# A hybrid decoder trunk on eight cores: mLSTM states, three transposes and a few splits moved to other places

## The chip, the cores and the metric

The kernel runs on the eight cores of one Trainium2 chip. All cores run the same program on different data and exchange nothing. Each core has its own TensorE (PE), VectorE (DVE), ScalarE (ACT), GpSimd (POOL) and SyncE (SP); each engine works through its own list of instructions in order, and semaphores tie the lists together. The metric is the time of one execution on the device, in microseconds (us), which is that of the slowest core.

## The reference

One layer over 1024 tokens of width 1024. Everything starts from one normalised input:

```python
u = rmsnorm(h, norm_g[l])
z = jnp.einsum('bsd,de->bse', u, w_in[l])
...
y_rg = rglru(rg_x, ...) * jax.nn.silu(rg_gate)
y_fox = forgetting_attention(fq, fk, fv, ff, ...) * jax.nn.silu(f_gate)
y_ml = mlstm(mq, mk, mv, mi, mf, mo, ...) * jax.nn.silu(m_gate)
y = jnp.concatenate([y_rg, y_fox, y_ml], axis=-1)
h = h + jnp.einsum('bse,ed->bsd', y, w_out[l])
gate = jax.nn.sigmoid(jnp.einsum('bsd,de->bse', rmsnorm(h, ple_norm_g[l]), w_ple_gate[l]))
h = h + gate * jnp.einsum('bsp,pd->bsd', p[l], w_ple[l])
```

`rglru` is a causal convolution and a gated linear recurrence over 512 channels. `forgetting_attention` has 8 heads of 64, with normalised queries and keys and a decay from cumulated forget gates. `mlstm` has 4 heads of 128 with a 128 x 128 matrix state each; within a chunk of 128 tokens it works as attention, between chunks through the state, which is a weighted sum of outer products of keys and values.

## The kernel before

Each core makes the output of its own 128 tokens and needs all tokens before them, so every core projects eight blocks (units) of 128 tokens for keys, values and states; the last block is its own. For exactness each product of two float32 matrices is made of three matmuls: high part by high part, high by low, low by high. A weight chunk of 128 x 512 is loaded by SP (`main_raw`, `own_raw`, `late_raw`), ACT makes the rounded high part (`main_hi`, line 921; `late_hi`, line 1201), and DVE the remainder (`main_lo`, line 1283; `late_lo`, line 1674). POOL does both for the `own` chunks (lines 459 and 461). Three matmuls on one chunk (lines 473 to 475) are called a step here.

PE's list is an order written out by hand. Phase 0 makes the attention values; phases 1 to 4 are loops of 64 steps, step i being chunk i % 8 of unit i // 8. Phase 1 is the recurrence's input, phases 2 and 3 are keys and values of two mLSTM heads each, phase 4 the attention keys. Smaller jobs hang at step numbers (`extra`), and projections of the core's own tokens (`own(j)`) stand behind the steps that `OWN_AT` lists. After phase 4 comes a loop over `BESIDE`: 4 `own` steps and then 36 `tail` steps (gates, then the output projection), with the attention heads between them: scores, exponentials on ACT (`probabilities`), transposes of them in two halves (`probs_transposes(h, r)`), copies out of PSUM by ACT (`probs_out`, half 0) and DVE (half 1). At the end come transposes of the residual, the `ple` products and the gate's 16 steps.

Step 0 of a unit in phases 2 and 3 writes a PSUM bank that the unit two before it used, so `main` waits for that unit's keys to be copied out (`ml_keys`, line 1538, semaphore `s_mk`, after ACT's `ml_values`, line 1094):

```python
if g == 2:
    pe.wait_ge(*((s_zx, 7 + unit) if unit < 2 else (s_mk, unit - 1)))
elif g == 3:
    pe.wait_ge(s_mk, NB + unit - 1)
```

`state(q, b)` adds the product of unit b + 1's keys `kw` and values `vt` to the state of head pair q (line 763); it waits for the same copies, and its count `s_st` frees those two buffers for the unit two later. `own(8)`, the first query projection, stands behind step 7 of phase 2 and starts only when ACT has taken `tok` out of bank `pO` (`s_ot` at 1); `four_transposes` of `tok` waits for the same.

ACT, DVE and POOL follow lists that are written to match. In the loop behind phase 4, `HIGH_AT`, `LOW_AT`, `EARLY_AT` and `LATE_AT` give the loop index at which a tail or late chunk is split. `gate_parts` are two ACT passes over a bank of gates (lines 1069 and 1070).

Of the kernel before, what the change touches and what calls it, by code (L numbers as in the profile page):

```python
# [5 lines left out]
ALU = mybir.AluOpType  # L6
# [9 lines left out]
KD = D // P  # L16
HALF = 512
NB = S // P
OWN = NB - 1
# [9 lines left out]
FOX_H, FOX_D = 8, 64  # L29
# [28 lines left out]

TAIL_LAST = {3: 1, KD + 3: 2}

HIGH_AT = {0: (2,), 1: (3,), 3: (4,), 4: (5,), 5: (6,), 6: (7,), 8: (8, 9), 10: (10,), 11: (11, 12), **{n - 1: (n,) for n in range(13, N_TAIL)}}
LOW_AT = {0: (2,), 1: (3,), 3: (4,), 4: (5,), 7: (6,), 8: (7,), 9: (8,), 10: (9,), 12: (10, 11), **{n + 1: (n,) for n in range(12, 26)},
          27: (26, 27), 28: (28,), 29: (29, 30), 30: (31,), **{n - 1: (n,) for n in range(32, N_TAIL)}}

# [99 lines left out]
def hybrid(nc, io):  # L164
    ctx = ExitStack()
    with ctx:
# [276 lines left out]
        @block.gpsimd  # L443
        def _(g):

            g.memset(wg[:, :, 2 * NG:].bitcast(F32), 0.0).then_inc(s_wg, 1)
            g.wait_ge(s_wg, 1)
            g.wait_ge(l_wg, 16)
            g.tensor_copy(wg[:, :, 0:NG], wg_raw[:, :, :]).then_inc(s_wg, 1)
            g.wait_ge(s_wg, 2)  # L450
            g.tensor_tensor(wg[:, :, NG:2 * NG], wg_raw[:, :, :], wg[:, :, 0:NG], ALU.subtract).then_inc(s_wg, 1)

            for j in range(len(OWN_STEPS)):
                i = j % OWN_RING
                g.wait_ge(l_own[i], 16 * (j // OWN_RING + 1))
                if j == O_PLE:

                    g.wait_ge(s_sc, 2)
                g.tensor_copy(own_h[i][:, :], own_raw[i][:, :]).then_inc(s_oh, 1)  # L459
                g.wait_ge(s_oh, j + 1)  # L460
                g.tensor_tensor(own_l[i][:, :], own_raw[i][:, :], own_h[i][:, :], ALU.subtract).then_inc(s_osp, 1)  # L461
            for n in LOW_POOL:
                g.wait_ge(s_lh, n + 1)
                g.tensor_tensor(late_l[n][:, :], late_raw[n][:, :], late_h[n][:, :], ALU.subtract).then_inc(s_lsp, 1)  # L464

        @block.tensor
        def _(pe):
# [328 lines left out]
            def phase(g, blocks, extra):  # L796
# [15 lines left out]
                18: [lambda: rg_gates(0, 0)],  # L812
                20: [lambda: rg_gates(0, 1)],
                22: [lambda: gate_columns()],
                35: [lambda: gate_sums()],
                43: [lambda: gate_maxima()],
                50: [lambda: rg_gates(1, 0)],
                54: [lambda: rg_gates(1, 1)],
                58: [lambda: gate_spread()],
            })  # L820

            before = [OWN] + list(range(OWN))
            extra = {
                7: [lambda: four_transposes(tok, [(s_ot, 1), (s_eb, 1)], s_mqt)],
                16: [lambda: rg_gates(2, 0)],
                20: [lambda: rg_gates(2, 1)],
                14: [lambda: own_k_transposes(0, (s_tr, 1))],
# [3 lines left out]
                48: [lambda: rg_gates(3, 1)],  # L831
                46: [lambda: q_transposes()],
            }
            for b in range(OWN - 1):
                extra.setdefault(KD * (b + 2) + 6, []).append(lambda b=b: state(0, b))
            phase(2, before, extra)

            extra = {
                3: [lambda: state(0, OWN - 1)],
                7: [lambda: inter(0, (s_qs, 2))],  # L840
                15: [lambda: own_k_transposes(1, (s_md, 2))],
                18: [lambda: own_scores(1, (s_tr, 1))],
                23: [lambda: own_part(1, (s_oe, 2))],
            }
            for b in range(OWN - 1):
# [1 line left out]
            phase(3, before, extra)  # L847

            extra = {KD * (b + 1) + 7: [lambda b=b: k_transposes(b)] for b in range(NB - 1)}
            extra[3] = [lambda: state(1, OWN - 1)]  # L850
            extra[7] = [lambda: inter(1, (s_ins, 2))]
            phase(4, range(NB), extra)


# [53 lines left out]
        def _(act):  # L908
# [294 lines left out]
            for i in range(N_BESIDE):  # L1203
                if i in (24, 31):
                    r = i // 31
                    y_out((s_fo, 3 * r + 3), yh[1][:, 2 * r:2 * r + 2, :], fox_g[:, 2 * P * r:2 * P * (r + 1)])
                main_hi(*(N_MAIN + n for n in HIGH_AT.get(i, ())))
                if i in EARLY_AT:
                    late_hi(EARLY_AT[i])
                if i == 1:  # L1210
                    keys_out(NB - 1)
                if i == 2:
                    nc.scalar.preload_act_table_set("exp_and_others")
                if i == 7:
                    y_out((s_yt, 1), yh[2][:, :, :], pT[:, :])
                    probabilities(0)
                for h in range(FOX_H):
                    if i == PT1_AT[h] and h < FOX_H - 1:
                        probabilities(h + 1)
                    if i == PT0_AT[h]:  # L1220
                        probs_out(h)
                if i in (PT1_AT[3], PT1_AT[6] + 1):
                    fox_gate_out(i // (PT1_AT[3] + 1))
                if i == 9:
                    act.wait_ge(s_og, 2)
                    gate_parts((s_tu, 1), pA0, mg_t, fox_o)
                if i == 16:
                    act.wait_ge(s_og, 3)
                    gate_parts((s_tu, 2), pA1, fox_g, fox_o)
                if i == 15:  # L1230
                    y_out((s_yr, 1), yh[0][:, :, :], y_rg[:, :, :].rearrange("p e t -> p (e t)"))
                if i == 21:
                    for h in range(2):
                        act.dma_start(x_own[h][:, :], io["x"][OWN, :, half(h)]).then_inc(l_xo, 16)
                late_hi(*LATE_AT.get(i, ()))
# [28 lines left out]
        def _(dve):  # L1264
# [368 lines left out]
            for b in range(NB):  # L1633
                if b == 6:
                    dve.wait_ge(s_ot, 3)
                    stt(mg_t[:, :], mg_t[:, :], 1.0, pO[:, :], ALU.add, ALU.mult).then_inc(s_og, 1)
                    dve.wait_ge(s_og, 1)
                    stt(ml_og[:, :], ml_og[:, :], 1.0, mg_t[:, :], ALU.add, ALU.mult).then_inc(s_og, 1)
                normalise(b + 1, FOX_K_BANK[b], eps_r[:, b:b + 1])
                if b:  # L1640
                    keys_out(b - 1)
                if b == 2:
                    ml_sum(1)
                if b == 6:
                    ml_out(0)
                if b == NB - 1:
                    ml_out(1)
                if b == 6:
                    dve.wait_ge(s_pTh, 1)
                    v.tensor_tensor(pT_l[:, :, :], pT_raw[:, :, :], pT_h[:, :, :], ALU.subtract).then_inc(s_pTl, 1)  # L1650
                    main_lo(N_MAIN, N_MAIN + 1)
# [24 lines left out]
            for i in range(N_BESIDE):  # L1676
                if i == 1:
                    keys_out(NB - 1)
                for h in range(FOX_H):
                    if i == PT1_AT[h]:  # L1680
                        probs_out(h)
                    if i == SCORES_AT[h]:
                        maxima(h)
                if i == 8:
                    y_low(0, yl[2][:, :, :], pT[:, :], yh[2][:, :, :])
                if i == 10:
                    dve.wait_ge(s_ot, 5)
                    stt(mg_t[:, :], fox_o[:, :], 1.0, mg_t[:, :], ALU.add, ALU.mult).then_inc(s_og, 1)
                if i == 13:
                    y_flat = y_rg[:, :, :].rearrange("p c t -> p (c t)")  # L1690
                    dve.wait_ge(s_rgt, 1)
# [116 lines left out]
```

## Time and profile before

| | |
|---|---|
| median of 3 runs | 389.98 us (389.95 to 391.76) |
| the profiled execution | 390.45 us; its slowest core, core 3, has a span of 388.6 us |
| spans of the cores | 382.4 to 388.6 us |
| busy share on core 3 | PE 94%, DVE 55%, ACT 50%, POOL 23% |
| granted TensorE clock | 0.997 to 1.000 on all cores |

The span runs from a core's first to its last instruction. A wait is idle time of an engine just before an instruction, with the engine, tile and line that ended it. Times of single instructions are counted from the start of the span.

### The profile page before, as it was taken

The page shows a single profiled execution, that of the slowest core. Times are in us where ns is not written, and L with a number is a line of the kernel's source. Part 1 is how long each engine was busy: PE and PEld are TensorE (multiplying, and loading weights), DVE is VectorE, ACT ScalarE, POOL GpSimd, SP SyncE. Part 2 cuts the span into 40 slices and gives each one's busy share as a digit, 9 for nine tenths or more (in the row PEclk, how much of TensorE's full clock was granted, in tenths as well). Part 3 has the DMA queues.
Part 4 walks back from the last instruction along what each step waited for, and adds up shares of the span by engine and source line. Part 5 has one row for each costly group of instructions (what it writes and reads, how often), then busy time and mean ns, then how long its engine had stood idle before and what let it go on. Part 6 is the DMA issues. An engine that isn't in the chain of part 4 may idle for free. (4 is left out here: it accounts for less than half of the span.)

```text
span 388.6 us, 4803 instructions; the slowest of 8 cores (382.4 to 388.6 us)
## 1 busy us (share of the span) xinstructions
PE 365.4 (94%) x1749; PEld 285.3 (73%) x1749; DVE 215.3 (55%) x389; ACT 194.2 (50%) x344; POOL 91.0 (23%) x91
## 2 busy tenths in 40 slices
PE   1999999999999999999899999899999889999795
PEld 1888878768767777876687887688888555767684
DVE  2641593615897933974651103433326899768576
ACT  3654971445839536539610003315126786665575
POOL 0100177512000065700000000365680062000220
PEclk9999999999999999999999999999999999999999
DMA  6999983302021132100700006421344975354861
GB/s 174 319 254 265 316 263 93 96 32 57 22 54 29 52 83 56 55 3 0 216 2 0 0 2 168 126 90 54 110 121 99 284 214 130 88 166 131 224 185 54
DMA packets 24279, 45.51 MB, mean 117 GB/s; under 512 B 2816, under 2 KB 3648, under 8 KB 24256
## 3 DMA queue, kind: packets, MB, share of 16 engines
q1 hardware_dynamic: 23552, 44.53, 40.1%
q10 hardware_dynamic: 704, 0.69, 0.7%
q8 instruction: 14, 0.23, 0.3%
q14 instruction: 9, 0.07, 0.1%
HBM read 44.64 MB, written 0.52 MB: 116 GB/s over the span
## 5 line engine op out<-in xcount | busy, mean ns | idle before, releaser
L459 POOL CAST own_h<-own_raw 128x512 fp32r<-128x512 f32 x40 | 28.4, 709 | 218.2 <-DMA own_raw<-in_w_own 195.9
L473 PE MATMUL pA<-main_h,xh 128*128 128x512 f32 x188 | 78.4, 417 | 0.0
L475 PE MATMUL pA<-main_h,xl 128*128 128x512 f32 x188 | 73.6, 392 | 0.0
L474 PE MATMUL pA<-main_l,xh 128*128 128x512 f32 x188 | 73.3, 390 | 0.0
L1283 DVE TENSOR_TENSOR main_l<-main_raw,main_h 128x512 fp32r<-128x512 f32 x82 | 59.8, 762 | 10.9 <-ACT main_h L921 10.5
L461 POOL TENSOR_TENSOR own_l<-own_raw,own_h 128x512 fp32r<-128x512 f32 x40 | 56.1, 1402 | 3.2
L921 ACT ACTIVATE main_h<-main_raw 128x512 fp32r<-128x512 f32 x82 | 47.9, 623 | 10.6 <-DMA main_raw<-in_w_all 10.2
L475 PEld LDWEIGHTS pA<-main_h,xl 128*128 128x128 f32 x188 | 35.3, 188 | 7.9
L474 PEld LDWEIGHTS pA<-main_l,xh 128*128 128x128 f32 x188 | 35.4, 188 | 7.0 <-issue 1.0
L473 PEld LDWEIGHTS pA<-main_h,xh 128*128 128x128 f32 x188 | 35.3, 188 | 7.1 <-issue 1.0
L473 PE MATMUL pA<-xh,main_h 128*128 128x512 f32 x64 | 27.5, 429 | 0.0
L1538 DVE TENSOR_SCALAR kw<-pA,col_kw 128x128 f32<-128x128 f32 x28 | 8.5, 345 | 31.5 <-ACT vt L1094 31.5
L1300 DVE SCALAR_TENSOR_TENSOR xl<-xraw,prm,xh 128x512 fp32r<-128x512 f32 x16 | 11.9, 751 | 24.6 <-ACT xh L929 24.4
L475 PE MATMUL pA<-xh,main_l 128*128 128x512 f32 x64 | 25.0, 391 | 0.0
L474 PE MATMUL pA<-xl,main_h 128*128 128x512 f32 x64 | 24.9, 390 | 0.0
L1351 DVE SCALAR_TENSOR_TENSOR xc<-zx,prm,xc 128x512 f32<-128x512 f32 (+3 forms) x24 | 22.7, 951 | 2.5 <-ACT xc L971 1.8
L1503 DVE TENSOR_REDUCE hs<-sq 128x8 f32<-128x512 f32 x9 | 6.2, 684 | 29.2 <-ACT sq L1055 29.2
L1094 ACT ACTIVATE vt<-pA,stat 128x256 f32<-128x256 f32 x16 | 7.5, 471 | 28.6 <-PE pA L475 28.5
L929 ACT ACTIVATE xh<-xraw,prm 128x512 fp32r<-128x512 f32 x16 | 11.5, 724 | 18.4 <-DMA xraw<-in_xT 13.8
L464 POOL TENSOR_TENSOR late_l<-late_raw,late_h 128x512 fp32r<-128x512 f32 x4 | 5.2, 1309 | 46.5 <-ACT late_h L1201 46.5
L607 PE MATMUL pS<-xc,wad 128*128 128x512 f32 x32 | 15.1, 595 | 0.4 <-DVE xc L1351 0.4
L473 PEld LDWEIGHTS pA<-xh,main_h 128*128 128x128 f32 x64 | 12.0, 188 | 3.7 <-issue 1.5
(359 smaller groups left out, 710.2 us busy)
## 6 DMA issues: line engine op xcount, KB each, us to landing
main_raw<-in_w_all SPq DMA_DIRECT2D x40, 256.0 KB, 5.5
own_raw<-in_w_own SPq DMA_DIRECT2D x36, 256.0 KB, 2.7
main_raw<-in_w_out SPq DMA_DIRECT2D x24, 256.0 KB, 3.7
xraw<-in_xT SPq DMA_DIRECT2D x16, 256.0 KB, 8.9
xn<-in_x SPq DMA_DIRECT2D x8, 512.0 KB, 9.9
main_raw<-in_w_own SPq DMA_DIRECT2D x12, 256.0 KB, 6.0
late_raw<-in_w_gate SPq DMA_DIRECT2D x10, 256.0 KB, 7.7
main_raw<-in_w_gate SPq DMA_DIRECT2D x6, 256.0 KB, 10.1
```

Of the source, the lines that this page charges most:

```text
L459: g.tensor_copy(own_h[i][:, :], own_raw[i][:, :]).then_inc(s_oh, 1)
L461: g.tensor_tensor(own_l[i][:, :], own_raw[i][:, :], own_h[i][:, :], ALU.subtract).then_inc(s_osp, 1)
L473: mm(bank, st_h, mv_h, start=first, stop=False)
L474: mm(bank, st_h, mv_l, start=False, stop=False)
L475: return mm(bank, st_l, mv_h, start=False, stop=last)
L607: mm(pS[:, half(gate)], wad[:, gate, c, :], xc[c % 2][:, half(h)], start=True, stop=True).then_inc(s_rgp, 1)
L921: af(main_h[i][:, :], main_raw[i][:, :], ACT.Copy).then_inc(s_mh, 1)
L929: af(xh[:, k, half(h)], xraw[n][:, :], ACT.Identity, scale=prm[:, C_NG + k:C_NG + k + 1])\
L1283: v.tensor_tensor(main_l[i][:, :], main_raw[i][:, :], main_h[i][:, :], ALU.subtract).then_inc(s_msp, 1)
L1300: stt(xl[:, k, half(h)], xraw[n][:, :], prm[:, C_NG + k:C_NG + k + 1], xh[:, k, half(h)], ALU.mult, ALU.subtract).then_inc(s_xl, 1)
L1351: stt(xc[c % 2][:, lo:hi], zx[c % 3][:, lo - j:hi - j], prm[:, tap:tap + 1], xc[c % 2][:, lo:hi], ALU.mult, ALU.add).then_inc(s_cv, 1)
L1538: last = v.tensor_scalar(to[:, i, :], bank[:, i * CH:(i + 1) * CH], w, None, ALU.mult)
```

## The change

No instruction is added or removed; places change. On PE, `gate_sums`, `rg_gates(1, 1)` and `four_transposes` of phases 1 and 2 go back by one step. The states of head pair 0 go from step 6 of a unit to step 2 of the next one, the last two of them into phase 3; the last state of pair 1 goes from step 3 to step 6 of phase 4, and both `inter` jobs four and three steps back; two small jobs of phase 3 by one step. On ACT, the first `gate_parts` go from index 9 to 11 with the splits around them spread anew, and the split of the last tail chunk goes ahead of `late_hi(2)`. On DVE, the low parts of `pT` and of the first two tail chunks go from block 6 to block 5 of phase 4, and the gate product `mg_t` from index 10 to 12. On POOL, the split of the four `ple` chunks waits for the sixth scores instead of the second.

```diff
-HIGH_AT = {0: (2,), 1: (3,), 3: (4,), 4: (5,), 5: (6,), 6: (7,), 8: (8, 9), 10: (10,), 11: (11, 12), **{n - 1: (n,) for n in range(13, N_TAIL)}}
+HIGH_AT = {0: (2,), 1: (3,), 3: (4,), 4: (5,), 5: (6,), 6: (7,), 8: (8, 9), 9: (10,), 10: (11,), 12: (12, 13), **{n - 1: (n,) for n in range(14, N_TAIL - 1)}}
+HIGH_AT[N_TAIL - 3] += (N_TAIL - 1,)
...
-                    g.wait_ge(s_sc, 2)
+                    g.wait_ge(s_sc, FOX_H - 2)
...
-                35: [lambda: gate_sums()],
+                36: [lambda: gate_sums()],
...
-                54: [lambda: rg_gates(1, 1)],
+                55: [lambda: rg_gates(1, 1)],
...
-                7: [lambda: four_transposes(tok, [(s_ot, 1), (s_eb, 1)], s_mqt)],
+                8: [lambda: four_transposes(tok, [(s_ot, 1), (s_eb, 1)], s_mqt)],
...
-            for b in range(OWN - 1):
-                extra.setdefault(KD * (b + 2) + 6, []).append(lambda b=b: state(0, b))
+            for b in range(OWN - 2):
+                extra.setdefault(KD * (b + 3) + 2, []).append(lambda b=b: state(0, b))
...
-                3: [lambda: state(0, OWN - 1)],
-                7: [lambda: inter(0, (s_qs, 2))],
-                15: [lambda: own_k_transposes(1, (s_md, 2))],
-                18: [lambda: own_scores(1, (s_tr, 1))],
+                2: [lambda: state(0, OWN - 2)],
+                7: [lambda: state(0, OWN - 1)],
+                11: [lambda: inter(0, (s_qs, 2))],
+                16: [lambda: own_k_transposes(1, (s_md, 2))],
+                19: [lambda: own_scores(1, (s_tr, 1))],
...
-            extra[3] = [lambda: state(1, OWN - 1)]
-            extra[7] = [lambda: inter(1, (s_ins, 2))]
+            extra[6] = [lambda: state(1, OWN - 1)]
+            extra[10] = [lambda: inter(1, (s_ins, 2))]
...
-                if i == 9:
+                if i == 11:
                     act.wait_ge(s_og, 2)
                     gate_parts((s_tu, 1), pA0, mg_t, fox_o)
...
-                if b == 6:
+                if b == 5:
                     dve.wait_ge(s_pTh, 1)
```

Three places show it. The first is PE at the end of phase 2's first unit: `main_h_54` is step 7's chunk, `own_h_81` that of `own(8)`, `main_h_57` that of step 8. Before:

```order
L663 MATMUL pT<-cst,tok 128x128 x4
L473 MATMUL pA<-main_h_54,xh 128x512
L474 MATMUL pA<-main_l_64,xh 128x512
L475 MATMUL pA<-main_h_54,xl 128x512
L473 MATMUL pO<-own_h_81,xh 128x512
L474 MATMUL pO<-own_l_85,xh 128x512
L475 MATMUL pO<-own_h_81,xl 128x512
```

And now, on the same engine at the same place:

```order
L474 MATMUL pA<-main_h_54,xh 128x512
L475 MATMUL pA<-main_l_64,xh 128x512
L476 MATMUL pA<-main_h_54,xl 128x512
L474 MATMUL pO<-own_h_81,xh 128x512
L475 MATMUL pO<-own_l_85,xh 128x512
L476 MATMUL pO<-own_h_81,xl 128x512
L664 MATMUL pT<-cst,tok 128x128 x4
```

The transposes of `tok` now stand behind step 7 and behind `own(8)`.

The second place is PE where phase 2 ends: `kw_197` and `vt_199` are the buffers of unit 6, `main_h_53` and `main_h_54` the chunks of steps 62 and 63, `main_h_55` and `main_h_56` those of steps 0 and 1 of phase 3. Before:

```order
L763 MATMUL pCV<-vt_199,kw_197 128x130 x2
L473 MATMUL pA<-main_h_53,xh 128x512
L474 MATMUL pA<-main_l_63,xh 128x512
L475 MATMUL pA<-main_h_53,xl 128x512
L473 MATMUL pA<-main_h_54,xh 128x512
L474 MATMUL pA<-main_l_64,xh 128x512
L475 MATMUL pA<-main_h_54,xl 128x512
L473 MATMUL pA<-main_h_55,xh 128x512
L474 MATMUL pA<-main_l_65,xh 128x512
L475 MATMUL pA<-main_h_55,xl 128x512
L473 MATMUL pA<-main_h_56,xh 128x512
L474 MATMUL pA<-main_l_66,xh 128x512
```

And now, where the piece begins one row into step 62:

```order
L475 MATMUL pA<-main_l_63,xh 128x512
L476 MATMUL pA<-main_h_53,xl 128x512
L474 MATMUL pA<-main_h_54,xh 128x512
L475 MATMUL pA<-main_l_64,xh 128x512
L476 MATMUL pA<-main_h_54,xl 128x512
L474 MATMUL pA<-main_h_55,xh 128x512
L475 MATMUL pA<-main_l_65,xh 128x512
L476 MATMUL pA<-main_h_55,xl 128x512
L474 MATMUL pA<-main_h_56,xh 128x512
L475 MATMUL pA<-main_l_66,xh 128x512
L476 MATMUL pA<-main_h_56,xl 128x512
L764 MATMUL pCV<-vt_199,kw_197 128x130 x2
```

`state(0, 5)` went back by four steps and now stands behind steps 0 and 1 of phase 3.

The third place is ACT at indexes 9 to 12 of the loop behind phase 4: `main_h_51` to `main_h_54` are tail chunks 10 to 13, `probsT_171` is the first head's `probs_out`, `mg_t` and `fox_o` are `gate_parts`. Before:

```order
L1070 ACTIVATE fox_o<-pA,stat 128x512
L921 ACTIVATE main_h_51<-main_raw_71 128x512
L921 ACTIVATE main_h_52<-main_raw_72 128x512
L921 ACTIVATE main_h_53<-main_raw_73 128x512
L1107 ACTIVATE probsT_171<-pT 128x512
L921 ACTIVATE main_h_54<-main_raw_74 128x512
L1100 ACTIVATE probs,fox_den<-pCV,fox_max 128x1024
```

And now, on the same engine:

```order
L923 ACTIVATE main_h_52<-main_raw_72 128x512
L1109 ACTIVATE probsT_171<-pT 128x512
L1071 ACTIVATE mg_t<-pA,stat 128x512
L1072 ACTIVATE fox_o<-pA,stat 128x512
L923 ACTIVATE main_h_53<-main_raw_73 128x512
L923 ACTIVATE main_h_54<-main_raw_74 128x512
L1102 ACTIVATE probs,fox_den<-pCV,fox_max 128x1024
```

`probs_out` of the first head now stands ahead of both `gate_parts` and of one split.

## Rows read from the trace of the kernel before

**Rows 1.** The page: busy time of the engines, and the chain that ended last.
```profile
PE 365.4 (94%) x1749; PEld 285.3 (73%) x1749; DVE 215.3 (55%) x389; ACT 194.2 (50%) x344; POOL 91.0 (23%) x91
...
ACT main_h L921 1%; DVE ht L1733 0%; DVE th L1731 0%; ACT L1257 0%; ACT hT_h L1248 0%; ACT th L1260 0%; ACT th L1247 0%; ACT fin L1255 0%; ACT fin L1253 0%; DVEq L1730 0%
```

**Rows 2.** The view of the cores: span and mean granted clock of two.
```profile
core 3: 388.6 us, clock 0.998
core 7: 388.0 us, clock 1.000
```

**Rows 3.** Waits of PE on core 3: total us, times, longest us.
```profile
PE pCV L763 <- DVE kw L1538: 3.7, 3, 1.9
PE pA L473 <- DVE main_l L1283: 1.9, 1, 1.9
PE pT L706 <- ACT probsT L1107: 1.1, 1, 1.1
PE pS L677 <- DVE kn L1510: 0.8, 1, 0.8
PE pT L778 <- DVE ml_n L1595: 0.8, 1, 0.8
PE pT L663 <- ACT tok L1049: 0.7, 1, 0.7
PE pT L706 <- DVE probsT L1557: 0.7, 1, 0.7
PE pCV L631 <- DVE gi L1418: 0.5, 1, 0.5
```

**Rows 4.** The same view on core 7, two of its rows.
```profile
PE pCV L763 <- DVE kw L1538: 2.5, 3, 1.2
PE pA L473 <- DVE main_l L1283: 1.6, 1, 1.6
```

**Rows 5.** Timeline of PE, core 3, phase 2: start, us, instruction, idle before.
```profile
129.36 0.39 PE L474 MATMUL pA<-main_l,xh 128*128 128x512 f32 x1
129.59 0.39 PE L475 MATMUL pA<-main_h,xl 128*128 128x512 f32 x1
130.66 0.65 PE L663 MATMUL pT<-cst,tok 128*128 128x128 f32 x4 [0.69 <-ACT tok L1049]
...
137.99 0.38 PE L731 MATMUL pT<-cst,kw 128*128 128x128 f32 x2
...
188.47 0.71 PE L763 MATMUL pCV<-vt,kw 128*128 128x130 f32 x4 [1.22 <-DVE kw L1538]
```

**Rows 6.** Timeline of DVE, core 3: keys copied out in phase 2.
```profile
136.83 0.47 DVE L1533 TENSOR_SCALAR kw<-pA,stat 128x256 f32<-128x256 f32 x1
...
187.81 0.61 DVE L1538 TENSOR_SCALAR kw<-pA,col_kw 128x128 f32<-128x128 f32 x2
```

**Rows 7.** Timeline of DVE, core 3, the end of phase 4.
```profile
295.14 0.69 DVE L1636 SCALAR_TENSOR_TENSOR mg_t<-mg_t,pO 128x512 f32<-128x512 f32 x1 [2.35 <-ACT mg_t L1178]
...
301.64 1.29 DVE L1283 TENSOR_TENSOR main_l<-main_raw,main_h 128x512 fp32r<-128x512 f32 x2
302.84 0.68 DVE L1503 TENSOR_REDUCE hs<-sq 128x8 f32<-128x512 f32 x1
```

**Rows 8.** Windows, core 3: length, busy PE, PEld, DVE, ACT, POOL; clock, DMA share, GB/s.
```profile
314.20:323.60 9.40, 8.27 (x43) 5.78 (x42) 9.01 (x10) 7.73 (x15) 8.99 (x8) 1.00 0.49 144
338.40:347.60 9.20, 9.20 (x67) 6.45 (x65) 6.78 (x11) 5.28 (x11) 0.00 (x0) 1.00 0.48 153
```

**Rows 9.** Timeline of DVE, core 3: a low part in the first window.
```profile
317.68 1.76 DVE L1283 TENSOR_TENSOR main_l<-main_raw,main_h 128x512 fp32r<-128x512 f32 x1
```

**Rows 10.** Timeline of ACT, core 3, from the last tail chunks on.
```profile
365.69 0.63 ACT L1201 ACTIVATE late_h<-late_raw 128x512 fp32r<-128x512 f32 x1 [2.58 <-DMA late_raw<-in_w_gate]
...
371.55 0.37 ACT L1248 ACTIVATE hT_h<-pCV,prm 128x128 fp32r<-128x128 f32 x1 [0.42 <-PE pCV L873]
```

**Rows 11.** The loads of `late_raw`, core 3, from issue to landing.
```profile
DMA to landing us min/median/max: 6.6/7.7/9.4
```

More of the change, by code:

```diff
@@ L1678, in _ @@
                     keys_out(NB - 1)
+                if i == 12:
+                    dve.wait_ge(s_ot, 5)
+                    stt(mg_t[:, :], fox_o[:, :], 1.0, mg_t[:, :], ALU.add, ALU.mult).then_inc(s_og, 1)
                 for h in range(FOX_H):
@@ L1685, in _ @@
                     y_low(0, yl[2][:, :, :], pT[:, :], yh[2][:, :, :])
-                if i == 10:
-                    dve.wait_ge(s_ot, 5)
-                    stt(mg_t[:, :], fox_o[:, :], 1.0, mg_t[:, :], ALU.add, ALU.mult).then_inc(s_og, 1)
                 if i == 13:
```

## Prediction

> **What bounds the kernel now.** I read the page first. PE is busy for 94% of the span, DVE for 55% and ACT for 50% [rows 1]. So PE's list is the program's clock, and time can only be won where PE stands idle, or at the end, where the chain of work that ended last runs through ACT's split of the tail chunks, a table load, `hT_h`, tanh and DVE [rows 1]. The view of the cores then tells which core sets the time: core 3 with 388.6 us and core 7 close behind with 388.0, both at a granted clock of practically 1 [rows 2], so I count on both. The profiled execution took 390.45 us, which leaves 1.85 us around the span, and the median of the runs is 0.47 below it.
>
> The third view is the waits of PE. Eight rows on core 3 sum to 10.2 us [rows 3], and nearly all are of a kind that a place in the list can mend: PE arrives at a small job before the copy that the job reads is made. On core 7 two of them are smaller, 2.5 us for the states and 1.6 for the low part [rows 4].
>
> The timeline gives two prices. In a step, one matmul starts 0.23 us after the other (129.36 to 129.59), so a step is 3 x 0.23 = 0.69 us. A wait costs a little more than its idle time: from 129.59 to 130.66 are 1.07 us, of which 0.23 is the normal distance and 0.69 the wait, so some 0.15 is lost beside it [rows 5]. I charge 0.15 for each wait removed or added.
>
> **The change part by part.** Nothing is added, so each edit is worth the idle time that it closes, less what opens elsewhere.
>
> *A, the small jobs of phases 1 and 2* (`gate_sums`, `rg_gates(1, 1)`, `four_transposes`). The first and the last wait 0.5 and 0.69 [rows 3, 5]. They look like separate gains, but each job hangs on DVE and ACT chains that are themselves fed by the jobs before it: when PE doesn't wait at the first, it comes to the next one earlier, and the chain there does not. The transposes of `tok` moreover stand in front of `own(8)`, which waits for the same copy of ACT; moving them behind it leaves PE waiting at `own(8)` itself. And the next job, `own_k_transposes`, started at 137.99 where its `kw` was ready at 136.83 + 0.47 = 137.30 [rows 5, 6]: PE can come 0.69 earlier, and then it waits there. So one step in all is won, 0.7. The bounds are 0 (every wait moves to the next job) and, from both waits with their surcharge, 0.7 + 0.5 + 0.3 = 1.5.
>
> *B, the states of pair 0.* The row of `state` holds three waits, 3.7 us [rows 3]. Of these 1.9 is the last state of pair 1, 1.22 is `state(0, 5)` [rows 5] and the rest, 0.6, `state(0, 4)`. With the surcharge the two of pair 0 cost 0.75 + 1.37 = 2.1. A state now comes four steps later, 2.8 us, more than either wait. But step 0 of the next unit waits for the very same copies of `kw`, and it stands only two steps, 1.38, behind the state's old place. For `state(0, 4)` this covers the 0.6. For `state(0, 5)`, PE would have begun it at 188.47 - 1.22 - 0.16 = 187.09; without the state it reaches phase 3's step 0 at 187.09 + 1.38 = 188.47, and 0.75 earlier because the wait before is gone: 187.72. The copies are ready at 187.81 + 0.61 = 188.42 [rows 6]. How far they come forward with PE the trace can't show: not at all (the gain is then 1.25) or by the full 0.75 (then 2.1). I take 0.4, as they hang partly on gates that PE makes earlier now: 188.02, a wait of 0.3 that costs 0.45. B gives 1.65, between 0.5 (should the same happen at `state(0, 4)`) and 2.1.
>
> *C, the last state of pair 1.* The wait of 1.9 costs 2.05. Its place moves by three steps of phase 4 and one `own` step, 4 x 0.69 = 2.8, so it is covered, and phase 4's step 0 doesn't read this bank. I take off 0.15, for one further wait for a split chunk that the earlier PE may now meet: 1.9 on core 3. On core 7, 2.5 less 1.2 and 0.6 leaves 0.7 [rows 4], so C gives 0.7 there. The lower bound is 0. `inter` moves along by three steps; what reads it is much later.
>
> *D, the end of phase 4.* Two low parts of 1.29 stand just ahead of the reduction from which `kn` is made, 301.64 to 302.84 [rows 7], and PE waits 0.8 for `kn` and 0.8 for `ml_n` behind it [rows 3]. A block earlier DVE sits idle for 2.35 in front of 295.14 [rows 7], room for both. The chain comes 1.2 earlier, so D is 1.2; both waits fully gone would be 1.9, and 0 would be a split not made in time for DVE at the earlier place.
>
> *E, the loop behind phase 4.* `gate_parts`, two passes of ACT over 512 columns, no longer stands ahead of `probs_out(0)`: the wait of 1.1 goes, 1.25 with the surcharge. The two passes now delay the second head's probabilities instead, for which PE comes later; between 0 and 1.2 I take 0.25 off. The `ple` split moves too. While it runs, DVE and POOL are both busy without a break, 9.01 and 8.99 of 9.4 us [rows 8], and a low part takes 1.76 [rows 9] where two take 1.29 [rows 7]: 1.1 lost in that one. The wait of 0.7 for DVE's `probsT` comes out of that backlog; without it 0.8 is won. Where the sixth scores are done, between 338.4 and 347.6, DVE has 9.2 - 6.78 = 2.4 us to spare and POOL none of its own work [rows 8]. I take off 0.3 for the part that does not fit. E: 1.25 - 0.25 + 0.8 - 0.3 = 1.5, between 0 and 2.05.
>
> *F, the end.* PE's 1.9 for a low part goes: ACT splits the last tail chunk behind `late_hi(2)`, which itself waits 2.58 for its load [rows 10], and now splits it ahead. But the end is set by ACT, not by that wait. ACT still stands for the load, and saves behind it only the one split, 0.6 (as `late_hi` of the same shape, 0.63), and the 0.42 that `hT_h` waited for PE's late transposes [rows 10]. F is 1.0, between 0 and the full 1.9 + 0.15 (1.75 on core 7).
>
> **The sum.** Core 3: 0.7 + 1.65 + 1.9 + 1.2 + 1.5 + 1.0 = 7.95, so 380.65. Core 7: the same with 0.7 for C, 6.75, so 381.25, and it becomes the slowest. With 1.85 around the span that is 383.1 for an execution like the profiled one, and 382.6 against the median of the runs.
>
> **The rivals.**
>
> *All waits go.* The chains come forward with PE, and no partner wait opens. On core 7 with the upper bounds: 1.5 + 2.1 + 0.85 + 1.9 + 2.05 + 1.75 = 10.15, that is 377.85 + 1.85 - 0.47 = 379.2. For it speaks that the waits are short against the moves; against it that A and B have partners at 0.69 and 1.38 behind [rows 5, 6].
>
> *The waits are pushed on.* Each earlier arrival meets the next copy: A 0, B and C 0.7 each, D 0.6, E 0.8, F 0.5, in sum 3.3, which gives 386.1. For it speaks that one DVE chain feeds several of the waits; against it DVE's 45% of idle time [rows 1].
>
> *The split takes its contention along.* At the new place DVE's low parts meet POOL again. Four chunks at 1.1 each would cost DVE 4.4 us against 2.4 of spare time [rows 8, 9]; PE waits for the other 2.0 in place of the 0.3 that I charged, and the time is 384.3. The Trainium skill ("SBUF — State Buffer", section "Who interferes with whom") has this as a rule: a DVE instruction with two SBUF inputs and a GpSimd instruction that reads SBUF exclude each other, and whoever comes first holds the other up for its whole length. The slowed low part agrees with it, and by it a moved split is not a cheaper split. Against the rival stands the idle time, and that POOL's work is needed by PE only behind the loop.
>
> *Slower than before.* `late_hi(2)` waits for its load already, and ACT comes to it some 6 us sooner. These loads land 6.6 to 9.4 us after their issue [rows 11], and their issue moves forward with the program. Should the moved splits of eight cores crowd the loads so that one lands over 9.4 + 6.75, about 16 us, after issue, the end would stand where it was, and every further microsecond is one of loss: at 17 it is 391. A DMA share of 0.5 [rows 8] speaks against it.
>
> **How the numbers follow.** My forecast has 0.63, with a range of its own from 380.5 to 384.5; all waits gone 0.11; pushed on 0.16; contention moved along 0.06; slower 0.04. Values below 379.5 and above 386.4 are left to less than 2 in 10. What a measurement of this kernel can tell from no change is about 0.5%, 1.9 us. Only part of the last case, and the far end of the pushed waits, lies above 388.0: faster 0.92, same 0.05, slower 0.03.
>
> **What would show it.** In the waits of PE, the rows of `state`, of `probsT` and of the low part should be gone, and in their place a short wait of a step on `kw` at the start of phase 3 (B) and one at `own(8)` or `own_k_transposes` (A). DVE's low parts near 316 to 323 should take 0.65 each, and some near 340 more (E). The reduction of the last keys should stand right behind `sq` (D). ACT should still wait for a late load (F), and core 7 should be no shorter than core 3. I would be wrong if `state` kept its wait, if the split on POOL made heads 6 and 7 wait, or if the wait for late loads grew by as much as the rest shrank.

## The result and the profile after

The changed kernel takes 385.28 us (median of 4 runs, 384.4 to 389.66), the kernel before 390.35 beside it: a ratio of 0.987 with an interval of 0.9826 to 0.9915. It is faster by some 5 us. The forecast was 382.6 with a range of 379.5 to 386.4, so direction and range held. It lies outside the forecast's own narrower range of 380.5 to 384.5, and the gain is two thirds of the 7.4 us that were predicted. The profiled execution took 385.12 us.

The page's busy row and its chain, beside [rows 1]:

```profile
PE 365.2 (95%) x1749; PEld 285.8 (75%) x1749; DVE 215.3 (56%) x389; ACT 194.5 (51%) x344; POOL 91.5 (24%) x91
...
ACT main_h L923 1%; DVE ht L1735 0%; DVE th L1733 0%; ACT L1259 0%; ACT hT_h L1250 0%; ACT th L1262 0%; ACT th L1249 0%; ACT fin L1257 0%; ACT fin L1255 0%; DVEq L1732 0%
```

PE has the same work in a shorter span, and the end still runs through the same chain. The view of the cores, beside [rows 2]:

```profile
core 1: 383.0 us, clock 1.000
core 2: 383.3 us, clock 0.999
core 3: 377.9 us, clock 0.998
...
core 7: 377.9 us, clock 0.997
```

This is the row to stop at. Core 3 went from 388.6 to 377.9 and core 7 from 388.0 to 377.9, over 10 us each, more than forecast for either. But the time is now that of core 2, which had 386.0 before and won only 2.7. The waits of PE on core 3, beside [rows 3] (total us, times, longest us; line numbers are one higher than before in PE's list, two in ACT's and DVE's):

```profile
PE pA L489 <- ACT main_h L923: 6.4, 1, 6.4
PE pT L732 <- DVE kw L1535: 0.8, 1, 0.8
PE pT L779 <- DVE ml_n L1597: 0.5, 1, 0.5
PE pA L474 <- DVE main_l L1285: 0.5, 1, 0.5
PE pA L474 <- DVE kw L1540: 0.3, 1, 0.3
```

The same view on core 2:

```profile
PE pA L489 <- ACT main_h L923: 9.9, 1, 9.9
PE pT L732 <- DVE kw L1535: 0.7, 1, 0.7
PE pS L474 <- DVE hT_l L1727: 0.6, 1, 0.6
PE pCV L875 <- DVE ht L1717: 0.5, 1, 0.5
```

Of the eight waits before, all but a smaller one for `ml_n` are gone; three short new ones stand in their place, among them 0.8 for `kw` at `own_k_transposes` (L732). The first row is PE's wait for its first split weight chunk, at the very start. On core 3 it was 8.2 us before and is 6.4 now; on core 2 it was 5.9 and is 9.9.

To compare kernels without that, I cut each core's PE list into stretches by the starts of instructions that every version has: the first gates of phase 1 (`pS<-xc,wad`), `own(12)`, the first transposes of attention keys (`pS<-cst,kn`), the first scores, the 13th and 24th steps of the output projection, and the last step. On core 3 of the changed kernel, for instance, the second stretch runs from 78.28 to 144.13, 65.85 us. Medians of the eight cores, with the lowest and highest:

| stretch, us | edits in it | before | after |
|---|---|---|---|
| PE's first wait | none | 7.41 (5.80 to 8.85) | 7.79 (6.02 to 9.92) |
| 1: to the first gates | none | 71.94 (71.46 to 72.72) | 72.27 (71.31 to 72.74) |
| 2: to `own(12)` | A | 65.32 (65.29 to 65.81) | 65.81 (65.64 to 65.88) |
| 3: to the keys of phase 4 | B, C | 110.67 (109.30 to 111.65) | 107.12 (107.11 to 107.25) |
| 4: to the first scores | D | 51.92 (51.91 to 52.06) | 50.77 (50.76 to 50.78) |
| 5: to step 13 of the output | E | 47.30 (47.28 to 47.31) | 45.36 (45.30 to 46.60) |
| 6: to step 24 | F | 10.34 (10.17 to 12.33) | 10.19 (10.17 to 10.22) |
| 7: to the last step | F | 15.38 (15.26 to 15.45) | 15.45 (15.26 to 17.25) |

Behind the first wait the median core runs 373.29 us before and 367.15 after, 6.1 less. Stretch 2 became longer. In stretch 5 two cores are off the rest, core 1 with 46.60 and core 5 with 45.79: on core 1 ACT's splits ahead of `probs_out` waited 1.58 us for a load, and PE then 1.3 for `probsT`, so this copy too can meet a late load.

Why, the timelines of core 3 show (start, us, instruction, idle before). PE at `own_k_transposes`, DVE and POOL of the changed kernel:

```profile
136.82 0.44 PE L732 MATMUL pT<-cst,kw 128*128 128x128 f32 x2 [0.80 <-DVE kw L1535]
```

```profile
132.79 3.58 DVE L1353 SCALAR_TENSOR_TENSOR xc<-zx,prm,xc 128x512 f32<-128x512 f32 x3
136.29 0.48 DVE L1535 TENSOR_SCALAR kw<-pA,stat 128x256 f32<-128x256 f32 x1
```

```profile
132.68 0.67 POOL L460 CAST own_h<-own_raw 128x512 fp32r<-128x512 f32 x1 [43.47 <-DMA own_raw<-in_w_own]
133.42 1.62 POOL L462 TENSOR_TENSOR own_l<-own_raw,own_h 128x512 fp32r<-128x512 f32 x1
```

And DVE and POOL of the kernel before at the same place:

```profile
134.36 2.55 DVE L1351 SCALAR_TENSOR_TENSOR xc<-zx,prm,xc 128x512 f32<-128x512 f32 x3
```

```profile
135.39 0.98 POOL L459 CAST own_h<-own_raw 128x512 fp32r<-128x512 f32 x1 [44.30 <-DMA own_raw<-in_w_own]
```

The three steps of DVE's convolution, which stand just ahead of the copy of `kw`, took 2.55 us before and take 3.58 now. PE frees the buffer of `own(8)` earlier, so the load of `own(12)` comes earlier, and POOL begins to split it at the same moment as DVE begins the convolution, where before it began one microsecond into it. The starts have to be counted from the first gates, as core 3 was 1.66 us ahead there already (78.28 against 79.94), its first wait being shorter. So counted, the convolution begins where it did (54.51 us behind the gates, before 54.42), POOL's split 1.05 earlier (54.40, before 55.45) and the copy of `kw` 1.1 later (58.01, before 56.89).

The same collision stands in the trace of the kernel before, on the one core whose stretch 2 is long there, core 6 with 65.81 against 65.29 to 65.41 elsewhere:

```profile
133.17 3.66 DVE L1351 SCALAR_TENSOR_TENSOR xc<-zx,prm,xc 128x512 f32<-128x512 f32 x3
```

```profile
133.97 0.61 POOL L459 CAST own_h<-own_raw 128x512 fp32r<-128x512 f32 x1 [44.06 <-DMA own_raw<-in_w_own]
```

POOL's split began 0.80 us into the convolution there, 1.03 on core 3, and the convolution took 3.66 us instead of 2.55.

The place of POOL's `ple` split, on core 3. DVE now:

```profile
329.77 1.23 DVE L1551 TENSOR_REDUCE fox_max<-pCV 128x1 f32<-128x1024 f32 x1 [1.25 <-PE pCV L694]
...
331.10 2.31 DVE L1285 TENSOR_TENSOR main_l<-main_raw,main_h 128x512 fp32r<-128x512 f32 x2
...
335.80 1.19 DVE L1285 TENSOR_TENSOR main_l<-main_raw,main_h 128x512 fp32r<-128x512 f32 x1
...
337.24 2.46 DVE L1285 TENSOR_TENSOR main_l<-main_raw,main_h 128x512 fp32r<-128x512 f32 x2
```

The low parts are slowed as they were in [rows 9], pairs taking 2.31 and 2.46 us where [rows 7] has 1.29, but no row of PE waits behind them.

ACT at the late loads on core 3, beside [rows 10], and on core 2:

```profile
355.40 2.62 ACT L1203 ACTIVATE late_h<-late_raw 128x512 fp32r<-128x512 f32 x4 [0.39 <-DMA late_raw<-in_w_gate]
```

```profile
361.06 2.57 ACT L1203 ACTIVATE late_h<-late_raw 128x512 fp32r<-128x512 f32 x4 [2.04 <-DMA late_raw<-in_w_gate]
```

On core 3 ACT waited 2.58 before and waits 0.39 now; on core 2 it waited 0.82 and waits 2.04, and there stretch 7 grew from 15.38 to 17.25. From issue to landing the late loads took 7.7 us in the median on core 3 [rows 11] and take 6.0 now; on core 2 it was 6.3 and is 8.1.

### The profile page after: what moved, and what is told of

It reads as the page before. It is cut to its first block and busy times, and to the rows that moved or that the text cites. A ratio compares the mean times of both kernels' runs of the same rounds, so it can differ in the third digit from the quotient of the medians.

```text
span 383.3 us, 4803 instructions; the slowest of 8 cores (377.9 to 383.3 us)
## 1 busy us (share of the span) xinstructions
PE 365.2 (95%) x1749; PEld 285.8 (75%) x1749; DVE 215.3 (56%) x389; ACT 194.5 (51%) x344; POOL 91.5 (24%) x91
## 5 line engine op out<-in xcount | busy, mean ns | idle before, releaser
L460 POOL CAST own_h<-own_raw 128x512 fp32r<-128x512 f32 x40 | 29.4, 734 | 236.2 <-DMA own_raw<-in_w_own 193.0
L474 PE MATMUL pA<-main_h,xh 128*128 128x512 f32 x188 | 78.2, 416 | 0.8 <-DVE main_l L1285 0.5
L1285 DVE TENSOR_TENSOR main_l<-main_raw,main_h 128x512 fp32r<-128x512 f32 x82 | 59.0, 754 | 7.8 <-ACT main_h L923 7.3
L462 POOL TENSOR_TENSOR own_l<-own_raw,own_h 128x512 fp32r<-128x512 f32 x40 | 55.3, 1382 | 3.2
L1353 DVE SCALAR_TENSOR_TENSOR xc<-zx,prm,xc 128x512 f32<-128x512 f32 (+3 forms) x24 | 24.0, 1002 | 2.5 <-ACT xc L973 1.8
L489 PE MATMUL pA<-main_h,xh 128*128 128x512 f32 x16 | 5.5, 428 | 9.9 <-ACT main_h L923 9.9
```

Of the source, the lines that this page charges most:

```text
L474: mm(bank, st_h, mv_h, start=first, stop=False)
L1285: v.tensor_tensor(main_l[i][:, :], main_raw[i][:, :], main_h[i][:, :], ALU.subtract).then_inc(s_msp, 1)
L1353: stt(xc[c % 2][:, lo:hi], zx[c % 3][:, lo - j:hi - j], prm[:, tap:tap + 1], xc[c % 2][:, lo:hi], ALU.mult, ALU.add).then_inc(s_cv, 1)
```

## The experiments

**The kernel before, once more.** No edit.

> The kernel before, unchanged, profiled once more. Theory: the waits that hang on loads are drawn anew in every execution and on every core, namely PE's first wait (5.8 to 8.9 us over the cores in the first profile), the wait of the last state of pair 1 (1.9 on core 3, none on cores 0 and 5) and the wait for the low part of the last tail chunk (1.95 on core 3, none on most). So another core than 3 is the slowest or core 3 changes by over 1 us, and these three waits change by over 0.5 us on at least half of the cores, while the waits for kw in phase 2 (0.6 and 1.2), for probsT (1.1 and 0.7), for kn, ml_n and tok stay within 0.15 us. Rival: the waits belong to the core (its place on the chip, its data); then core 3 and core 7 show 1.9 and 1.6 for the low part again and are the slowest again.

Waits of PE on core 3:

```profile
PE pA L488 <- ACT main_h L921: 8.5, 1, 8.5
PE pCV L763 <- DVE kw L1538: 3.0, 3, 1.2
PE pT L706 <- ACT probsT L1107: 1.1, 1, 1.1
...
PE pA L473 <- DVE main_l L1283: 0.5, 1, 0.5
```

The longest wait of a state is 1.2 now, not 1.9, and the wait for the last low part 0.5 instead of 1.95. Core 7, which had 1.6 for it, has none; cores 1, 5 and 6, which had none, have 1.0, 0.8 and 1.4. The first wait moved by over 2 us on six cores (core 1: 6.3 to 9.1; core 7: 8.7 to 6.6), stretch 3 by over 0.5 us on five and stretch 6 on five, while stretches 2, 4 and 5 have the same medians within 0.02. So C, F and the start change with each execution; B, D and E do not here, and A only on the one core where POOL's split met the convolution (core 6 then, core 7 with 65.87 now). That C hangs on loads shows in ACT's rows on core 3 of the first profile (start, us, instruction, idle before):

```profile
242.03 1.33 ACT L921 ACTIVATE main_h<-main_raw 128x512 fp32r<-128x512 f32 x2 [2.13 <-DMA main_raw<-in_w_all]
243.26 0.46 ACT L1094 ACTIVATE vt<-pA,stat 128x256 f32<-128x256 f32 x1
```

The copy of the last unit's `vt` stands behind two splits whose load ACT awaits for 2.13 us, that of `kw` (244.00) behind both, and at 244.65 PE begins the state, 1.89 late.

The time of this execution was 393.03 us, those of the next seven 393.29, 385.88, 389.40, 389.47, 389.11, 390.25 and 391.99. They are single executions, and in several of them some cores had a lower granted clock (here cores 6 and 7 with means of 0.985 and 0.981), so the stretches are compared, and not the times.

**The small jobs alone (A).**

```diff
-                35: [lambda: gate_sums()],
+                36: [lambda: gate_sums()],
-                54: [lambda: rg_gates(1, 1)],
+                55: [lambda: rg_gates(1, 1)],
-                7: [lambda: four_transposes(tok, ...)],
+                8: [lambda: four_transposes(tok, ...)],
```

> Only the three small jobs of phases 1 and 2 moved back by one step. Theory: PE comes to own(8) earlier, its buffer is reloaded earlier, and POOL's split of the reloaded chunk falls on DVE's three convolution steps, which take about 3.5 us in place of 2.55; own_k_transposes then wait 0.7 to 0.9, and from the first gates of phase 1 to the twelfth own projection PE is 0.3 to 0.6 later than in the kernel before, where the prediction had 0.7 earlier. Rival: the copies of kw come late because the chain of the gates is itself begun later; then the convolution takes 2.3 to 2.6 and begins later against PE.

PE's waits in this place, on core 0:

```profile
127.45 0.50 PE L473 MATMUL pA<-main_h,xh 128*128 128x512 f32 x1 [0.50 <-DVE main_l L1283]
135.94 0.44 PE L731 MATMUL pT<-cst,kw 128*128 128x128 f32 x2 [0.67 <-DVE kw L1533]
```

The convolution takes 3.46 us here (it began at 132.03, POOL's split at 132.22), and 3.46 to 3.65 on cores 1 to 6. Stretch 2 has a median of 65.65 in place of 65.32. A by itself loses 0.3 us. The first row is a second new wait: the low part of step 7's chunk, formerly hidden behind the wait for `tok`.

**The changed kernel with POOL's split held back.** One wait more on POOL, for the first keys of phase 2:

```diff
+                if j == 3 * OWN_RING:
+                    g.wait_ge(s_mk, 1)
```

> The changed kernel, with one wait more on POOL: the split of own chunk 12 begins when the first keys of phase 2 are copied out. Theory of the collision: the three convolution steps take 2.3 us in place of 3.5, own_k_transposes wait under 0.15, and the stretch from the first gates of phase 1 to the twelfth own projection is 0.8 to 1.1 us shorter than in the changed kernel on every core. Rival (the gates' chain is late): the convolution is as fast, but the wait at own_k_transposes stays above 0.5. A third outcome would be that the chunks split later make PE wait at the own projections behind, by 1 us or more.

DVE, and POOL, on core 3:

```profile
132.34 2.32 DVE L1355 SCALAR_TENSOR_TENSOR xc<-zx,prm,xc 128x512 f32<-128x512 f32 x3
134.57 0.48 DVE L1537 TENSOR_SCALAR kw<-pA,stat 128x256 f32<-128x256 f32 x1
```

```profile
135.19 0.61 POOL L462 CAST own_h<-own_raw 128x512 fp32r<-128x512 f32 x1 [46.10 <-DVE kw L1537]
```

The convolution takes 2.32 us, the wait at `own_k_transposes` is gone on every core, and stretch 2 is 64.73 to 64.89 us: 0.9 to 1.2 less than in the changed kernel, and 0.57 less than before (medians). This settles the cause of A's loss: the collision with POOL, not a late chain of gates. Without the collision A is worth almost the 0.7 of the prediction.

**The states alone (B and C).** The edits of the two tables of states, `inter`, `own_k_transposes` and `own_scores`, as in the diff of the change.

> Only the states of both pairs and the jobs of phases 3 and 4 beside them moved. As the prediction has it, the waits of state for kw go on every core, and at the first step of phase 3 PE waits some 0.3 for kw; pair 0's part of the gain is 1.65 on every core, and that of pair 1 as large as the wait that the loads give. From the twelfth own projection to the first keys of phase 4, PE is 2.2 to 4.5 us earlier than in the kernel before, least on cores where the last state did not wait. Rival: a wait on kw at the first step of each unit takes back half or more, and under 1.2 us are won on most cores.

PE's waits on core 5:

```profile
PE pA L473 <- DVE main_l L1284: 1.7, 1, 1.7
...
PE pA L473 <- DVE kw L1539: 0.3, 1, 0.3
```

No wait of a state is left, the short one of 0.3 on `kw` opens at the first step of phase 3, and stretch 3 is 107.11 to 107.13 on all cores, from 109.30 to 111.65. Core 5, where the last state had not waited, wins 2.2, so B is 2.2; the rest, up to 2.3 (core 2) and 2.05 on core 3, is C. The variation between cores goes with C.

**The last split alone (F).**

```diff
-... **{n - 1: (n,) for n in range(13, N_TAIL)}}
+... **{n - 1: (n,) for n in range(13, N_TAIL - 1)}}
+HIGH_AT[N_TAIL - 3] += (N_TAIL - 1,)
```

> Only the split of the last tail chunk moved ahead of the late chunk's on ACT. Theory, as the prediction has it: PE's wait for the low part of the last tail chunk is gone or under 0.2 us on every core; from the middle of the output projection to the end PE wins what a core's load makes it wait, up to 2 us where the load lands late and 0 where it lands in time, and ACT's wait for the late load stays on some cores. Rival: the end stays as long as in the kernel before on every core, as the wait comes back at the late products.

Stretch 6 is 10.16 to 10.22 on every core: PE's wait is gone. Stretch 7 is 15.26 to 15.41 on six cores and 16.03 and 15.84 on two. ACT on core 2, one of these:

```profile
365.99 1.94 ACT L1202 ACTIVATE late_h<-late_raw 128x512 fp32r<-128x512 f32 x3 [1.41 <-DMA late_raw<-in_w_gate]
```

A late load can still cost: it no longer holds up the output projection, but it can hold up the gate, by 0.6 to 0.8 us here. In the old order a late load could hold up the gate as well: core 0 of the second profile of the kernel before has 16.19 in stretch 7, where ACT waited 1.50 for one. Both theories are half right.

**The `ple` split alone (half of E).**

```diff
-                    g.wait_ge(s_sc, 2)
+                    g.wait_ge(s_sc, FOX_H - 2)
```

> Only POOL's split of the four ple chunks moved from the second to the sixth scores. Theory: the low parts near 316 to 322 us take 0.65 each, PE's wait of 0.7 for probsT from DVE is gone on every core, and low parts near 335 to 342 take 1.1 to 1.2 each, without a wait of PE: 0.7 to 0.9 us are won between the first scores and the middle of the output projection. The wait for probsT from ACT (1.1) stays. Rival (the contention is only moved): PE waits over 0.4 us for DVE at the sixth to eighth head, and under 0.4 us are won.

Stretch 5 is 46.45 (46.44 to 46.49 on seven cores; core 7 has 48.06, with a granted clock of 0.83 from 316 to 326 us) in place of 47.30: 0.85 won, with the wait for `probsT` from DVE gone and that from ACT still there. At the new place low parts take 2.31 and 2.45 a pair, and nothing waits. The rival of contention taken along falls.

**The first `gate_parts` alone (the other half of E).** The index of `gate_parts` from 9 to 11, that of the gate product from 10 to 12, and `HIGH_AT` from 9 on as in the change, the last chunk left in its old place.

> Only the first gate_parts, the gate product and the splits around them moved in the loop behind phase 4. Theory: PE's wait of 1.1 for probsT from ACT is gone and 1.0 to 1.3 us are won; the wait of 0.7 for probsT from DVE stays, since POOL's split still lies beside it. Rival: the second head's probabilities come late, a wait of 0.3 to 1.2 us for probsT of the second head takes its place, and under 0.6 us are won.

Here my theory fell. Stretch 5 has a median of 47.31: nothing is won. PE's waits on core 0:

```profile
318.86 0.50 PE L473 MATMUL pA<-main_h,xh 128*128 128x512 f32 x1 [1.01 <-DVE main_l L1283]
323.65 0.63 PE L706 MATMUL pT<-cst,probs 128*128 128x128 f32 x4 [0.75 <-DVE probsT L1557]
```

The wait for ACT is gone, and a new one of 1.01 for a low part stands in its place. DVE there:

```profile
314.12 1.73 DVE L1681 SCALAR_TENSOR_TENSOR mg_t<-fox_o,mg_t 128x512 f32<-128x512 f32 x1
...
317.68 2.81 DVE L1283 TENSOR_TENSOR main_l<-main_raw,main_h 128x512 fp32r<-128x512 f32 x2
```

With POOL's split beside it DVE is behind by about as much as ACT was, and PE meets the one when it no longer meets the other. The two edits give 0 and 0.85 alone, and 1.94 together.

**The low parts alone (D).**

```diff
-                if b == 6:
+                if b == 5:
                     dve.wait_ge(s_pTh, 1)
```

> Only the three low parts moved on DVE from the last block but one of phase 4 to the block before. Theory: the wait of 0.8 for kn is gone, that of 0.8 for ml_n shrinks to 0.5 or less, and 1.0 to 1.3 us are won between the keys of the sixth and the first scores. Rival: the low parts, which then stand in front of the earlier block's reduction, make PE wait there, and under 0.5 us are won.

Stretch 4 is 50.76 to 50.82 on all cores, from 51.92: 1.15 won. The wait for `kn` is gone, that for `ml_n` is 0.5.

**Three timed versions.** The changed kernel again; the one with POOL's split held back; and that one with two moves on ACT: the high part of step 7's chunk ahead of the gate exponentials, and `tok` between the two halves of the roots.

```diff
+            main_hi(KD + 15)
             act.wait_ge(s_gd, N_GD)
...
-            main_hi(KD + 15)
-            rg_roots(1)
+            rg_roots(1, (0,))
...
             af(tok[:, :], pO[:, :], ACT.Identity, scale=r_own).then_inc(s_ot, 1)
+            rg_roots(1, (1,))
```

> The changed kernel, unchanged, timed in five rounds. Theory: on the median core the stretches behind the first gates are 6.0 to 6.4 us shorter than in the kernel before, whatever core is the slowest; the time, which is that of the core with the latest first load and the latest late load, falls by 4.5 to 7 us, a ratio of 0.982 to 0.989. Rival (the prediction's sum on the core that was slowest): 7 to 8 us in every round.

> The changed kernel with POOL's split of own chunk 12 behind the first keys of phase 2, timed. Theory of the collision: a further 1.0 us on every core, so 0.7 to 1.3 us less than the changed kernel in the same rounds, if the draws of the loads even out over five of them; the stretch from the first gates to the twelfth own projection is 64.7 to 64.9 us again, where the changed kernel has 65.6 to 65.9. Rival: the gain is lost in the chip's time because the slowest core is the one with the late loads, which the wait on POOL does not touch; then the two ratios do not differ by over 0.1%.

> As the kernel with POOL's split held back, and on ACT the high part of the last chunk of phase 2's first unit ahead of the gate exponentials, and tok between the two halves of the roots. The PE wait of 0.5 for that chunk's low part, which the moved small jobs brought up, should go, and own(8) should not wait for tok in its place: the stretch from the first gates to the twelfth own projection falls from 64.75 to 64.1 to 64.4 us. Rival: the copies of kw, half a microsecond behind, are then the limit, own_k_transposes wait 0.3 to 0.6 and the stretch stays at 64.6 or more.

| version | median us | ratio to before, interval | stretch 2, median | first wait |
|---|---|---|---|---|
| changed, again | 385.62 | 0.9857 (0.9835 to 0.9879) | 65.77 | 5.80 to 8.90 |
| POOL held back | 385.58 | 0.9859 (0.9835 to 0.9883) | 64.75 | 6.05 to 9.03 |
| and `tok` earlier | 385.73 | 0.9852 (0.9821 to 0.9883) | 64.44 | 5.69 to 8.88 |

The kernel before had 391.3 us in these rounds, so the changed one won 5.7, within the expected 4.5 to 7. On its median core it is 5.8 us shorter behind the first gates than the first profile of the kernel before, just short of the expected 6.0 to 6.4. Stretch 2 falls with POOL held back, by 0.8 to 1.1 us on every core, and then by a further 0.3 in the median, to 64.44, just outside the expected 64.1 to 64.4 (PE waits 0.2 for `tok` at `own(8)` there, so not the full half microsecond). The time of the chip does not follow: the three ratios can't be told apart. So the rival of the tenth run holds, though not for its reason. Over the four, four and six executions the mean of the eight cores' spans is 381.0, 380.1 and 380.0 us, so an average core did win 0.9; that of the slowest core is 383.9, 384.0 and 383.8.

The slowest cores lost what stretch 2 had won at a lower granted clock. On core 3 stretch 4 is 50.77 us in the changed kernel and 52.09 and 51.53 in the two others. The windows of core 3 behind 280 us, first of the changed kernel and then of the third version, show the granted clock in the third figure from the end, 1.00 and 0.96:

```profile
280.00:320.00 40.00, 39.50 (x181) 29.36 (x181) 28.40 (x56) 26.51 (x49) 7.56 (x8) 1.00 0.65 186
```

```profile
280.00:320.00 40.00, 39.56 (x178) 29.91 (x177) 26.74 (x53) 25.04 (x48) 8.79 (x9) 0.96 0.65 181
```

In these rounds cores 0 to 3 also lost 1.7 to 2.1 us at the end against the 15.27 of cores 5 to 7, as the windows of core 0 of the changed kernel show (length, busy PE, PEld, DVE, ACT and POOL, granted clock, DMA share, GB/s):

```profile
356.00:359.00 3.00, 3.00 (x15) 2.48 (x14) 2.43 (x4) 2.28 (x5) 0.05 (x1) 1.00 0.89 321
359.00:374.00 15.00, 15.00 (x74) 13.04 (x73) 10.22 (x21) 12.56 (x27) 5.52 (x4) 0.82 0.62 178
```

Stretch 7 is 17.0 to 17.3 on these four cores in the changed kernel, and 16.6 to 17.2 in the other two versions; on cores 2 and 3 stretch 3 is 108.7 to 109.2 in all three. The slowest core of each of the three profiles is core 2 or 3, so these times measure the clock as well. Whether the two further versions are faster by their one microsecond where the clock does not fall stays open; their stretches are shorter, their times are not shown to be.

## Why the prediction was right, and where it was wrong

**A was wrong in sign.** The forecast was 0.7 won; the stretch lost 0.5. The step that failed is "PE can come 0.69 earlier, and then it waits there": it took the copy of `kw` at its old time, or earlier with PE, and the copy came 1.1 us later (58.01 us behind the first gates, before 56.89). Nobody asked what the earlier `own(8)` triggers: it frees a buffer, a load, and a split on POOL that lands on DVE's convolution. With POOL held back the copy comes at 56.63, and the stretch shows the 0.57 that the argument was after. The Trainium skill ("SBUF — State Buffer", section "Who interferes with whom"), which the prediction weighed for the `ple` split alone, says that a DVE instruction with two SBUF inputs contends with a GpSimd instruction that reads SBUF. The convolution reads `zx` and `xc` and takes 2.32 us with POOL held back and 3.58 in the changed kernel, so the trace agrees; the contention did its damage at a place where I had not looked for it. It was not for the whole length of an instruction, as the prediction has it: alone the convolution takes 2.32 us and POOL's two instructions 0.61 and 1.30, 4.2 one after the other, and together they were done in 3.7 (132.68 to 136.37).

**B was undersized**, 2.2 for 1.65. The wait of 0.3 on `kw` at phase 3's first step came as forecast; step by step against the kernel before, core 5 of the run of the states alone leads by 0.3 us ahead of both waits, 1.15 behind the first and 2.15 behind the second and the new one. So the two are worth 0.85 and 1.0 (forecast 0.75 and 0.92). The other 0.3 came at no wait: the first matmul behind the gates of phase 2 needed 0.63 us to the start of the next one, and needs 0.31 where a state now stands between.

**C was right in mechanism and size on its cores**: 2.05 on core 3 (forecast 1.9), 0.9 on core 7 (0.7). What the forecast took for a property of core 3 depends on when ACT's loads land, and that is drawn anew in each execution.

**D was right**: 1.15 for 1.2.

**E was undersized**, 1.94 for 1.5, and its parts were wrong. They don't add: `gate_parts` was not worth 1.25 less 0.25 by itself, but nothing, and 1.1 once POOL was out of the way. The charge of 0.3 for contention at the new place was not needed.

**F was mis-sized both ways.** On core 3 stretches 6 and 7 won 2.2 (forecast 1.0), since the load also landed sooner; on core 2 they lost 1.45, since it landed later.

**The sum was near for the cores it was made for, and not for the chip.** Behind the first gates core 3 won 9.2 us (forecast 7.95) and core 7 won 7.6 (forecast 6.75). That it came so near is in part luck, as A's miss of 1.2 was made up by B (0.55), E (0.44) and the draw in F. The step that failed is the last: the two slowest cores of one execution were taken for the two slowest ones of the next. They were slowest because their draws were bad, and C and F on them were part of these draws. The time is the highest of eight, each with a first wait between 6 and 10 us and late loads of its own. Before, it was core 3: 8.22 of first wait and 375.45 from there to the last step. After, it is core 2: 9.92 and 368.41. So 7.0 us of body were won, 1.7 given back by the draw of the first load, and 5.3 are left; within core 2's 368.41 another 1.9 is its late load. The mean span of the eight cores fell from 385.6 to 380.2 us, by 5.5: this is what an average core won, its first wait included, and the chip won about as much. In the four runs of the changed kernel the slowest core was 2, 5, 3 and 5; in the eleven later ones of the kernel before it was core 3 five times, and else 0, 1, 4 or 6.

The rivals: the measured 385.3 lies nearer to the figures of two rivals, 386.1 (waits pushed on) and 384.3 (contention), than to the forecast's 382.6, and neither is why. (The 386.1 is reckoned from core 7; core 3, longer before and with the same 3.3 off, gives 386.7.) Waits pushed on happened in A, and in `gate_parts` alone. The split did take its contention along, as the pairs of 2.31 and 2.46 us show, but where PE does not wait for it. The slower case, a late load that lands later, is what happened to core 2, for 1.9 us and not for seven.

## What to carry to other kernels

Before summing gains on the slowest core, split its waits into those that every core shows alike and those that vary between cores: the first are the kernel's, the second are drawn again in the next run, and the slowest core can be another. When a step moves forward, follow the buffer that it frees: to the load, to the engine that handles the landed data, and to the instruction of another engine that it then runs beside. And two engines that are late by the same amount hide each other: mending one gives nothing until the other is mended too.

## What the runs showed of the hardware

PE's first wait, for the same first loads, lay between 5.3 and 9.9 us over the cores of the profiles, and each core had early and late ones. In the second profile of the changed kernel the granted clock of core 0 was 0.82 from 359 to 374 us with PE busy in every microsecond of that window and of the 3 us before, where it was 1.00. It is a steady level and not a mixture of full and half clock: from 362 to 374 us every window of 3 us has 0.81, and matmuls of 512 columns start 0.26 us apart, where they started 0.23 apart before the fall. Cores 1 to 3 have 0.81 from 363 to 375 us as well; cores 4 to 7 have 1.00 there, three of them with PE busy throughout, too. What made the clock fall was not tested.

Three DVE instructions with two SBUF inputs took 2.32 us alone and 3.46 to 3.66 us beside POOL's split of one chunk, and a start of POOL 0.2 us sooner (0.80 us into them and not 1.03) went with the step from 2.55 to 3.66.
